# Expert rows by pairs: activation moved to ScalarE, signals for two rows, requests for u and v in alternation

## The edit

All signals between the engines now count pairs of rows. VectorE does the dots and nothing else of the activation. ScalarE does per pair: one square, two products with the gate, two tanh, two final products and two scaled matrices, with a wait on its own work between the steps. The factor of the tanh goes into the token rows (`xk`) and out of the gate. GpSimd asks for a pair of `u` and a pair of `v` in turn (in the last phase the `u` pair is one round ahead). The ring of scaled matrices goes from 11 to 10.

```diff
-DIAGS, LAST_DIAGS = 11, 32
+DIAGS, LAST_DIAGS = 10, 32
...
     def tick(self, ins):
+
+        return ins
+
+    def link(self, ins):
         self.n += 1
         ins.then_inc(self.sem, 1)
-
-    def link(self, ins):
-        self.tick(ins)
         self.engine.wait_ge(self.sem, self.n)
...
-            for n in range(LAST):
-                u_rows(n)
-                v_rows(n)
+            u_rows(0)
+            v_rows(0)
+            for n in range(1, LAST):
+                for q in range(HELD):
+                    u_rows(n, (q,))
+                    v_rows(n, (q,))
             u_rows(LAST)
             for n in range(LAST, PHASES * ROUNDS):
-                if n + 1 < PHASES * ROUNDS:
-                    u_rows(n + 1)
-                v_rows(n)
+                for q in range(HELD):
+                    if n + 1 < PHASES * ROUNDS:
+                        u_rows(n + 1, (q,))
+                    v_rows(n, (q,))
...
@@ VectorE, round_of @@
+                    if first + n >= GROUPS:
+
+                        dve.wait_ge(diag_ready, (first + n + 1 - GROUPS) * HELD)
                     for r in range(RING):
...
-                        dve.wait_ge(arrived[r], 16 * landed)
-                        V.scalar_tensor_tensor(out=ring[:, r, :], in0=ring[:, r, :], scalar=1.0, in1=token_rows(first + n)[r % PACK],
-                                               op0=ALU.mult, op1=ALU.mult,
-                                               accum_out=z[:, g * RING + r:g * RING + r + 1]).then_inc(u_used, 1)
-                    dve.wait_ge(u_used, RING + (first + n + 1) * RING)
-
-                    at_gate = (phase % 2 * ROUNDS + lo + n) * RING
-                    rows.tick(tt(gz[:, c], gate_all[:, at_gate:at_gate + RING], z[:, c], ALU.mult))
-                    rows.link(tt(zi[:, c], z[:, c], z[:, c], ALU.mult))
-                    rows.link(V.tensor_scalar(zi[:, c], zi[:, c], GELU_CUBE, 1.0, ALU.mult, ALU.add))
-                    rows.link(tt(zi[:, c], zi[:, c], z[:, c], ALU.mult))
-                    dve.sem_inc(zi_ready, 1)
-
-                    dve.wait_ge(ez_ready, first + n + 1)
-                    V.scalar_tensor_tensor(out=act_w[:, c], in0=ez[:, c], scalar=1.0, in1=gz[:, c], op0=ALU.add,
-                                           op1=ALU.mult).then_inc(act_ready, 1)
+                        if r % PACK == 0:
+                            dve.wait_ge(arrived[r // PACK], 16 * PACK * landed)
+                        ins = V.scalar_tensor_tensor(out=ring[:, r, :], in0=ring[:, r, :], scalar=1.0,
+                                                     in1=token_rows(first + n)[r % PACK], op0=ALU.mult, op1=ALU.mult,
+                                                     accum_out=z[:, g * RING + r:g * RING + r + 1])
+                        if r % PACK == PACK - 1:
+                            ins.then_inc(u_used, 1)
...
@@ ScalarE, pair_of, once a pair q of round n @@
+                    act.wait_ge(u_used, HELD + n * HELD + q + 1)
+                    A.activation(zz[:, both], z[:, both], ACT.Square, scale=GELU_CUBE ** 0.5 / GELU_SCALE)
+                    for m in range(PACK):
+                        ins = A.activation(col(gz, m), col(z, m), ACT.Copy, scale=gate_all[:, at_gate + m:at_gate + m + 1])
+                    rows.link(ins)
+                    for m in range(PACK):
+                        ins = A.activation(col(ez, m), col(zz, m), ACT.Tanh, scale=col(z, m), bias=col(z, m))
+                    rows.link(ins)
+                    for m in range(PACK):
+                        ins = A.activation(col(act_w, m), col(ez, m), ACT.Identity, scale=col(gz, m), bias=col(gz, m))
+                    rows.link(ins)
+                    if diagonal_free(n * HELD + q):
+                        act.wait_ge(v_used, 1 + HELD + diagonal_free(n * HELD + q))
+                    for m in range(PACK):
+                        ins = A.activation(diagonal(n * RING + q * PACK + m), stack[:, :], ACT.Copy, scale=col(act_w, m))
+                    ins.then_inc(diag_ready, 1)
...
@@ TensorE, round_of @@
-                                if s is halves[0]:
-                                    pe.wait_ge(diag_ready, (first + n) * RING + r + 1)
-                                    pe.wait_ge(arrived[r], 16 * landed)
+                                if s is halves[0] and r == q:
+                                    pe.wait_ge(diag_ready, (first + n) * HELD + q // PACK + 1)
+                                    pe.wait_ge(arrived[q // PACK], 16 * PACK * landed)
```

More of the change, by code:

```diff
@@ L44 @@
 RING = 8
+HELD = RING // 2
 GROUPS = TOPK // RING
@@ L227, in build @@
         xr = sb("xr", [P, TILES])
+        xk = sb("xk", [P, TILES])
         den = sb("den", [P, 4])
@@ L245, in build @@
         z = sb("z", [P, TOPK])
-        zi = sb("zi", [P, TOPK])
+        zz = sb("zz", [P, TOPK])
         ez = sb("ez", [P, TOPK])
@@ L273, in build @@
         bank_read = sem("bank_read")
[L274 to L277, removed]
+        u_in = [sem(f"u_in{q}") for q in range(HELD)]
+        v_in = [sem(f"v_in{q}") for q in range(HELD)]
+        u_more_in = [sem(f"u_more_in{q}") for q in range(HELD)]
+        v_more_in = [sem(f"v_more_in{q}") for q in range(HELD)]
         u_used = sem("u_used")
@@ L280, in build @@
         idx_ready = sem("idx_ready")
-        zi_ready = sem("zi_ready")
-        ez_ready = sem("ez_ready")
-        act_ready = sem("act_ready")
         diag_ready = sem("diag_ready")
@@ L288, in build @@
         acc_read = sem("acc_read")
-        dve_rows = sem("dve_rows")
+        act_rows = sem("act_rows")
         dve_side = sem("dve_side")
@@ L330, in diagonal, with diagonal_free @@
         def diagonal(row):
[L332 to L335, removed]
+            return diag[:, row % DIAGS, :] if row < LAST * RING else last_diag[:, row % LAST_DIAGS, :]
+        def diagonal_free(pair):
+            first, depth = (0, DIAGS // PACK) if pair < LAST * HELD else (LAST * HELD, LAST_DIAGS // PACK)
+            return max(0, pair + 1 - depth) if pair - first >= depth else 0
         def u_place(n):
@@ L464, in _ @@
             nc.gpsimd.memset(sT, 0.0).then_inc(cleared, 1)
-            pool.sem_inc(u_used, RING)
-            pool.sem_inc(v_used, 1 + RING)
+            pool.sem_inc(u_used, HELD)
+            pool.sem_inc(v_used, 1 + HELD)
             def fetch(ring, arrived, table, n, r):
@@ L472, in fetch @@
                     out=ring[:, r, :], out_offset=None, in_=table,
-                    in_offset=bass.IndirectOffsetOnAxis(ap=idx_all[:, at:at + 1], axis=0)).then_inc(arrived[r], 16)
+                    in_offset=bass.IndirectOffsetOnAxis(ap=idx_all[:, at:at + 1], axis=0)).then_inc(arrived[r // PACK], 16)
             def lent_back(chunk):
@@ L482, in depth, with u_rows @@
                 return 2 if n > LAST else 1
-            def u_rows(n):
+            def u_rows(n, pairs=range(HELD)):
                 ring, arrived, _ = u_place(n)
-                if n % GROUPS == 0:
+                if n % GROUPS == 0 and pairs[0] == 0:
                     pool.wait_ge(idx_ready, PACK * PACK * (n // GROUPS + 1))
-                for r in range(RING):
+                for r in range(pairs[0] * PACK, (pairs[-1] + 1) * PACK):
                     if n == 0:
@@ L493, in u_rows, with v_rows @@
                         pool.wait_ge(w_used, WRING + RINGED[-1] + 1)
-                    else:
-                        pool.wait_ge(u_used, RING + (n - depth(n)) * RING + r + 1)
+                    elif r % PACK == 0:
+                        pool.wait_ge(u_used, HELD + (n - depth(n)) * HELD + r // PACK + 1)
                     fetch(ring, arrived, u_d, n, r)
-            def v_rows(n):
+            def v_rows(n, pairs=range(HELD)):
                 ring, arrived, _ = v_place(n)
-                for r in range(RING):
+                for r in range(pairs[0] * PACK, (pairs[-1] + 1) * PACK):
                     if n == 0:
@@ L505, in v_rows @@
                         pool.wait_ge(scored, PHASES * SCORED - 1)
-                    else:
-                        pool.wait_ge(v_used, 1 + RING + (n - depth(n)) * RING + r + 1)
+                    elif r % PACK == 0:
+                        pool.wait_ge(v_used, 1 + HELD + (n - depth(n)) * HELD + r // PACK + 1)
                     fetch(ring, arrived, v_d, n, r)
-            for n in range(LAST):
-                u_rows(n)
-                v_rows(n)
+            u_rows(0)
[4 more added lines that the diff above has]
+                    v_rows(n, (q,))
             u_rows(LAST)
             for n in range(LAST, PHASES * ROUNDS):
-                if n + 1 < PHASES * ROUNDS:
-                    u_rows(n + 1)
-                v_rows(n)
+                for q in range(HELD):
+                    if n + 1 < PHASES * ROUNDS:
+                        u_rows(n + 1, (q,))
+                    v_rows(n, (q,))
         @block.vector
@@ L523, in _ @@
             chain = Chain(dve, dve_side)
-            rows = Chain(dve, dve_rows)
```

(39 more changed lines are left out.)

## The computation

```python
def chunk(args):
    xc, ec, gc = args                                       # 128 tokens, their experts, their gates
    uc = jnp.take(u, ec, axis=0)
    z = jnp.einsum('td,ted->te', xc, uc).astype(jnp.float32)
    act = jax.nn.gelu(z) * gc                               # the tanh form
    vc = jnp.take(v, ec, axis=0)
    return jnp.einsum('te,ted->td', act.astype(vc.dtype), vc)
```

## The kernel as it stood

| | before |
|---|---|
| timed, median of 3 | 1619.34 us (1619.24 to 1619.61) |
| the profiled execution, span | 1753.0 us |
| TensorE busy (matmul) | 1165.1 us, 66% |
| VectorE busy | 1110.0 us, 63% |
| ScalarE busy | 277.4 us, 16% |
| GpSimd busy | 1078.9 us, 62% |
| DMA traffic | 641.42 MB, mean 366 GB/s |

### Its profile

One profiled execution on the slowest core, in us unless ns is written; L12 is line 12 of the kernel. 1 busy time (PEld: TensorE's weight loads), 2 busy tenths in 40 slices (PEclk: granted clock), 3 DMA queues, 4 the chain that ended last, 5 costly groups with the idle time before them and its releaser, 6 DMA issues.

```text
span 1753.0 us, 16755 instructions
## 1 busy us (share of the span) xinstructions
PE 1165.1 (66%) x5265; PEld 751.2 (43%) x5265; DVE 1110.0 (63%) x2949; ACT 277.4 (16%) x810; POOL 1078.9 (62%) x1030
## 2 busy tenths in 40 slices
PE   7985575768787477865558568776637535554556
PEld 7974454545455256533226346443316313121212
DVE  3657575847656677876457578875637646565852
ACT  2221102211110211111111211121101111111110
POOL 0006554566875777677675777666647766666664
PEclk9997777878888779987789879888768768676768
DMA  8769879998999999999999999999989999999998
GB/s 337 298 279 357 313 269 337 349 396 337 393 405 410 388 346 380 412 411 409 392 380 414 410 336 382 412 412 409 387 309 340 377 350 358 374 364 371 362 362 309
DMA packets 163288, 641.42 MB, mean 366 GB/s; under 512 B 18522, under 2 KB 18818, under 8 KB 151170
## 3 DMA queue, kind: packets, MB, share of 16 engines
q0 software_dynamic: 147456, 536.94, 79.7%
q1 hardware_dynamic: 15746, 103.43, 14.9%
HBM read 639.24 MB, written 1.05 MB: 365 GB/s over the span
## 4 chain that ended last, share of the span: by engine, by line
PE 32%; issue 21%; DVE 15%; another core or an unknown queue 10%; POOL 10%; DMA 8%; ACT 4%; ACTq 0%; DVEq 0%; PEldq 0%; POOLq 0%
PE acc L1606 14%; PE bank L1344 8%; DVE u_ring L960 6%; POOL u_ring L471 5%; POOL v_ring L471 5%; DMA v_ring<-in_v,idx_all 4%; PE bank L1322 3%; DMA u_ring<-in_u,idx_all 3%; PE bank L1348 2%; ACT diag L1230 1%; PE bank L1556 1%; DVE arena L529 1%; DVE xn L529 1%; PE tr L1370 1%
## 5 line engine op out<-in xcount | busy, mean ns | idle before, releaser
L471 POOL DMA_INDIRECT v_ring<-in_v,idx_all x448 | 492.1, 1098 | 307.0 <-PE acc L1606 140.3
L471 POOL DMA_INDIRECT u_ring<-in_u,idx_all x448 | 463.1, 1034 | 283.3 <-issue 132.2
L1606 PE MATMUL acc<-v_ring,diag 128*64 128x512 f32 x1536 | 432.3, 692 | 185.1 <-ACT diag L1230 110.1
L960 DVE SCALAR_TENSOR_TENSOR u_ring<-u_ring,xrep 128x1024 f32<-128x1024 f32 x336 | 399.0, 1223 | 116.3 <-DMA u_ring<-in_u,idx_all 55.3
L1606 PEld LDWEIGHTS acc<-v_ring,diag 128*64 128x64 f32 x1536 | 198.7, 158 | 395.1 <-issue 246.6
L1606 PE MATMUL acc<-v_ring,xrep 128*64 128x512 f32 x256 | 94.1, 733 | 57.9 <-issue 57.9
L973 DVE SCALAR_TENSOR_TENSOR act_w<-ez,gz 128x8 f32<-128x8 f32 x64 | 10.8, 169 | 185.6 <-ACT ez L1217 134.7
L1606 PE MATMUL acc<-arena,xrep 128*64 128x512 f32 x256 | 84.3, 727 | 65.4 <-issue 45.4
L1348 PE MATMUL bank<-w_ring,xT 128*128 128x256 f32 x448 | 105.4, 397 | 15.0 <-issue 10.0
L1344 PE MATMUL bank<-xT,w_ring 128*128 128x128 f32 x704 | 99.8, 298 | 23.2 <-issue 21.8
L1028 ACT ACTIVATE arena<-bank 128x512 f32<-128x512 f32 (+1 forms) x58 | 31.0, 552 | 480.3 <-PE bank L1344 215.8
(11 more groups left out here) (180 smaller groups left out, 1416.0 us busy)
## 6 DMA issues: line engine op xcount, KB each, us to landing
w_ring<-in_wall SPq DMA_DIRECT2D x80, 1024.0 KB
u_ring<-in_u,idx_all POOLq DMA_INDIRECT x448
v_ring<-in_v,idx_all POOLq DMA_INDIRECT x448
kept<-in_wall SPq DMA_DIRECT2D x6, 1024.0 KB, 10.3
u_ring<-in_wall SPq DMA_DIRECT2D x4, 1024.0 KB, 9.9
arena<-in_wall SPq DMA_DIRECT2D x3, 1024.0 KB, 10.5
h<-in_x SPq DMA_DIRECT2D x2, 512.0 KB, 8.7
xrep<-in_gains SPq DMA_DIRECT2D x2, 512.0 KB, 14.3
```

The lines of the kernel that those rows point to most:

```text
L471: nc.gpsimd.indirect_dma_start(out=ring[:, r, :], out_offset=None, in_=table, in_offset=bass.IndirectOffsetOnAxis(ap=idx_all[:, at:at + 1] ...
L960: V.scalar_tensor_tensor(out=ring[:, r, :], in0=ring[:, r, :], scalar=1.0, in1=token_rows(first + n)[r % PACK], op0=ALU.mult, op1=ALU.mult ...
L1606: ins = M(acc[half(r % PACK), s], diagonal((first + n) * RING + r)[0], ring[:, r, s], start=False, stop=last and q + PACK == RING)
```

## Measured

Change in run time: +3.3%.

The changed kernel takes 1673.71 us (median of 4, 1669.36 to 1676.57) against 1619.29 us before: a ratio of 1.0331, interval 1.0319 to 1.0343. It is slower by 54 us.

A forecast was written before the change was run, and what follows sets the result against it. The prediction took the gather stretches to be bound by transfers, with about 44 us of DMA time unused elsewhere. Half back, about 22 us, gave 1619 - 22 = 1597 us; it predicted 1598 us, range 1572 to 1630 us.

The forecast's parts named there:

- the 44 us of unused DMA time: Four gather stretches outside 650 to 850 us: DMA time unused as slots come free late, about 44 us; half expected back.
- GpSimd keeps pairs of both tables under way: GpSimd's requests: alternating pairs keep transfers of both tables going; part of the about 22 us gain, no size of its own.
- VectorE out of the loop and TensorE beginning after two dots: Activation loop: VectorE leaves it, TensorE starts after two dots instead of eight; part of the about 22 us gain.
- ScalarE's price: ScalarE: 28 small operations a round instead of one, at 209 ns each, about 375 us over 64 rounds, none on the path.
- The other side named in the prediction: ScalarE's in-order pairs delay side work and v slots, GpSimd blocks; 10 us in each of four phases, 1660 us; slower: 0.22.

## Review

### Why the prediction was wrong

**The main cause.** The alternating requests are the loss. The changed kernel with GpSimd's requests of the first three phases put back to eight u rows and then eight v rows ("by rounds") took 1617.3 us, against 1673.7 us with a u pair and a v pair in turn and 1619.3 us before. GpSimd issues in program order. In the alternating order each u request stands behind a v request, which is due only when dots, activation and matmuls of an earlier pair are over: a u slot had been free for 11.3 us when it was asked for again, against 3.7 us by rounds. The time from a request to its landing fell from 14.3 us by rounds to about 7.8 us, the mean number of rows under way, counted in the traces, from 9.3 to 5.2, and the rate from about 410 to about 385 GB/s in the three phases with side work.

**The step that failed: the 44 us of unused DMA time, half of which was to come back.** The stretches with a DMA share of 0.90 to 0.95 came from a profiled execution of 1753 us, 134 us longer than the timed ones. Profiled again at 1618 us, the kernel before moves 411 GB/s between 260 and 450 us and 409 GB/s between 1350 and 1550 us; only some 10 us are left, at the very end. There was next to nothing to win: with the activation by pairs but the old order of requests the kernel took 1617.3 us, 2 us less than before. The sum began from time that the timed kernel did not lose. The 134 us between the span and the timed runs should have stopped it: a profile that long cannot say which stretches are slack.

**A second step that failed: "GpSimd keeps pairs of both tables under way".** It is the reverse, and this is where the 54 us went. By rounds the eight u requests depend on dots alone and go out in one burst, and the eight v requests stand behind them, so rows are still under way while VectorE is at side work. With the pairs in turn the dots of a round spread over 16.4 us instead of 10.0, and there is little in hand. 175 us of work added on VectorE cost 26 us in turn and 3 us by rounds.

**VectorE out of the loop and TensorE beginning after two dots: worth 2 us.** The prediction counted on both for its 22 us. The kernel with the old order of requests keeps both and is 2 us faster than before. VectorE's wait for ScalarE's tanh was real (69.7 us in the profile of 1618 us), but it passed while some 11 rows were under way.

**ScalarE's price: too small, and off the path only in the old order.** The prediction put 375 us more on ScalarE and nothing of it on the path. Its busy time grew by 484 us (277.4 to 761.2): single-column steps took 279 to 380 ns, not the 209 ns of the eight-column tanh. In the old order of requests the same activation costs nothing. In the alternating order a v slot waits for it: in the chain of waits from 312 to 350 us the activation of a pair stands for 2.6 us between its dots and its matmuls.

**The other side named in the prediction came true.** "GpSimd, now blocked at a v pair, also asks no u pair" was the mechanism, priced at 40 us; the loss was 54 us. With TensorE taking a constant matrix, so that v slots come free without waiting for dots and activation, the alternating order took 1645.5 us and the order by rounds 1618.0: 28 of the 56 us between the orders are that wait. What the prediction did not see is that GpSimd's own pace then counts: small memsets between its requests, with which gaps and requests took 53 us more in turn and 62 us more by rounds, cost 38.5 us in turn and 2.5 us by rounds. The other 28 us go with longer requests: with the constant matrix GpSimd spent 30 us more in its requests in turn than by rounds, and was held up only 6 us longer. No run shortened the requests, so that they are the cause of this half stays open.

### What to carry to other kernels

A request that one engine issues in program order also waits for every release ahead of it in that program. Here it paid to put the requests whose slots come free by the shortest chain ahead in one burst, and not to thread them singly between those that wait for a longer one. Judge such an order by the time from request to landing (in these runs 12 us and more went with at most 3.4 us above the best order's 1617.3 us, 11 us and less with 18 us or more) rather than by the issuer's waits or the DMA's busy share. Before adding up slack from a profile, compare its span with the timed runs.

### What the runs showed of the hardware

- An indirect request on GpSimd took 0.95 us at most with VectorE idle beside it (205 requests of the changed kernel), and up to 1.99 us beside a VectorE dot of two SBUF operands: over 1.2 us in 98 of 209 overlapping cases. With one operand in PSUM it was 0 of 144. The Trainium skill, "SBUF — State Buffer", section "Who interferes with whom", says that a VectorE instruction with two SBUF inputs contends with a GpSimd instruction that reads SBUF; this trace agrees with the 98 of 209 and 0 of 144. The request's column of row numbers lies in SBUF; that reading it is what collides is not shown here.
- The DMA share was 0.99 at 382 GB/s (changed kernel, 650 to 850 us) and 1.02 at 411 GB/s (kernel before, 260 to 450 us): a share near 1 does not show whether the queues are well filled here, and the rate does.
- Four waits on semaphores that had long been met, ahead of each of 768 requests, added no time that the trace shows, though they are in it as 1,536 more instructions: the gaps between the requests stayed at 0.30 us.
